# A hybrid diffusion block with a mixture of experts: six row buffers, rows gathered ahead of partial sums, a renumbered ring of weight slots, one transfer per part

## The diff under test

- The ring is renumbered: parts 0 and 1 now go to the slots in the x tile and the arena, parts 2 and 3 to `ahead`, 4 to 6 to the three last slots, 7 and 8 to `raw`. Parts 0 to 5 are asked for during the mixer and the router (before, all nine were). Parts 6 to 8 are asked for after the gathers of the first expert's rows have landed.
- A part is one transfer of 2 MB, 16 KB from each partition's row (before, two transfers of 8 KB a row each); the two `ahead` slots are still filled in halves the first time.
- The constants and the final gains are loaded at the start of the expert stage, before the late parts.
- The rows of expert n+2 are gathered before the partial sums of expert n, from six buffers (before, after them and from five).
- The sums of squares are added by four matmuls of 32 columns each, where one of 128 columns was; roots are two ScalarE operations per expert for all three blocks, where six were, and two VectorE steps more bring in the flags `fin` and `open`.
- The last expert's second layer writes the first layer's PSUM banks, and does not wait for the output of the expert before it to be read.

```diff
-TURNS_OF_X = 5
+TURNS_OF_X, LATE_TURNS = 6, 5
-FIRST_SLOT, X_SLOT = 5, 8
+AHEAD_SLOT, FIRST_SLOT, LAST_EARLY = 2, 4, 6
...
-                load_chunk(sp, a, s.raw[0], s.loaded[0], 0, 0)
...
-                load_part(sp, a, s.x_slot, s.loaded[X_SLOT], X_SLOT)
+                load_part(sp, a, s.x_slot, s.loaded[0], 0)
                 sp.wait_ge(split_low, 3 * NT - 2)
-                load_chunk(sp, a, s.raw[3], s.loaded[1], 0, 3)
-                load_chunk(sp, a, s.late_raw[0], s.loaded[2], 1, 0)
-                load_chunk(sp, a, s.late_raw[1], s.loaded[2], 1, 2)
+                load_part(sp, a, s.late_all, s.loaded[1], 1)
...
                 sp.wait_ge(mixed, NT + 1)
-                for i in range(FIRST_SLOT, X_SLOT):
+                for i in range(FIRST_SLOT, LAST_EARLY):
                     load_part(sp, a, s.last_slots[i - FIRST_SLOT], s.loaded[i], i)
-                sp.wait_ge(added, 2 * NT + 1)
-                load_chunk(sp, a, s.raw[1], s.loaded[0], 0, 2)
-                sp.wait_ge(logits, NT + 1)
-                load_chunk(sp, a, s.raw[2], s.loaded[1], 0, 1)
...
+    src = part_rows(a, i)
+    sp.dma_start(slot.rearrange("p (k n) -> p k n", k=src.shape[1]), src).then_inc(loaded, 16)
...
+def part_rows(a, i):
+
     n, c = part_order()[0][i]
-    for w, j in enumerate(part_chunks(c)):
-        load_chunk(sp, a, slot[:, w * CHUNK:(w + 1) * CHUNK], loaded, n, j)
+    e = expert(n)
+    return a.w_down[e].rearrange("(p k) n -> p k n", p=P) if c == 2 else a.w_gate_up[e][:, 4 * c:4 * c + 4, :]
...
         @block.sync
         def _(sp):
+            for b in range(FIRST_BLOCKS):
+                sp.wait_ge(s.first_gathered[b], 16)
+            sp.wait_ge(gathered[0], 16)
             sp.dma_start(x.consts[:], a.route_c).then_inc(c_in, 16)
             load_slices(sp, x.gate2_slices, a.vec_rows[3:4, :], c_in)
+            load_slices(sp, s.gain_slices, a.g_final, c_in)
             sp.dma_start(s.quads, a.quads).then_inc(c_in, 16)
-            for i in range(SLOTS, len(order)):
-                sp.wait_ge(used, i - SLOTS + 1)
-                if i - SLOTS + 1 == used_by(0, 2):
-                    load_slices(sp, s.gain_slices, a.g_final, s.first_in)
+            for i in range(LAST_EARLY, len(order)):
+                if i >= SLOTS:
+                    sp.wait_ge(used, i - SLOTS + 1)
                 load_part(sp, a, x.slots[i % SLOTS], loaded[i % SLOTS], i)
...
                 pool.wait_ge(x_turned, BLOCKS + n)
+                if n + 2 < NE:
+                    gather_x(n + 2)
                 if n >= NG:
                     gather_z(n)
-                if n + 2 < NE:
-                    gather_x(n + 2)
...
+                act.activation(x.root[:, n % 2, :], squares_sum(n), ACT.Sqrt, scale=1.0 / D, bias=x.eps[:, 0:1]).then_inc(rooted, 1)
+                act.activation(x.half[:, n % 2, :], squares_sum(n), ACT.Identity, scale=-0.5 / D, bias=x.eps[:, 1:2]).then_inc(rooted, 1)
...
+                c.step(tt(r, r, s.fin[:, :, e], ALU.mult))
+                c.step(tt(r, r, s.open[:, :, e], ALU.add))
...
-                pe.matmul(squares_sum(n, k), s.quads, x.ss[:, n % 2, b0:b1], start=True, stop=True).then_inc(summed, 1)
+                for g in range(GROUPS):
+                    last = pe.matmul(squares_sum(n)[quad(g), :], s.quads[:, quad(g)], x.ss[:, n % 2, :], start=True, stop=True)
+                last.then_inc(summed, 1)
...
-                if n >= 1:
+                if 1 <= n < LAST:
                     pe.wait_ge(y_ok, BLOCKS * n)
```

More of the change, by code:

```diff
@@ L1448, in _ @@
                     sp.wait_ge(wo_freed, c + 1)
-                    for w, (e, chunks) in enumerate(((1, (1, 3)), (0, (4, 5)))):
-                        load_chunk(sp, a, s.ahead[:, w, c * CHUNK:(c + 1) * CHUNK], s.loaded[3 + w], e, chunks[c])
+                    for w in range(2):
+                        load_half(sp, a, s.ahead[:, w, c * CHUNK:(c + 1) * CHUNK], s.loaded[AHEAD_SLOT + w], AHEAD_SLOT + w, c)
                 sp.wait_ge(mixed, NT + 1)
-                for i in range(FIRST_SLOT, X_SLOT):
+                for i in range(FIRST_SLOT, LAST_EARLY):
                     load_part(sp, a, s.last_slots[i - FIRST_SLOT], s.loaded[i], i)
-                sp.wait_ge(added, 2 * NT + 1)
-                load_chunk(sp, a, s.raw[1], s.loaded[0], 0, 2)
-                sp.wait_ge(logits, NT + 1)
-                load_chunk(sp, a, s.raw[2], s.loaded[1], 0, 1)
             @block.gpsimd
@@ L1937, in load_part, with load_half, parts_in @@
 def load_part(sp, a, slot, loaded, i):
+    src = part_rows(a, i)
+    sp.dma_start(slot.rearrange("p (k n) -> p k n", k=src.shape[1]), src).then_inc(loaded, 16)
+def load_half(sp, a, chunk, loaded, i, half):
+    src = part_rows(a, i)
+    k = src.shape[1] // 2
+    sp.dma_start(chunk.rearrange("p (k n) -> p k n", k=k), src[:, half * k:(half + 1) * k, :]).then_inc(loaded, 16)
+def part_rows(a, i):
     n, c = part_order()[0][i]
-    for w, j in enumerate(part_chunks(c)):
-        load_chunk(sp, a, slot[:, w * CHUNK:(w + 1) * CHUNK], loaded, n, j)
+    e = expert(n)
+    return a.w_down[e].rearrange("(p k) n -> p k n", p=P) if c == 2 else a.w_gate_up[e][:, 4 * c:4 * c + 4, :]
+def parts_in(i):
+    return 16 * (i // SLOTS + (2 if i % SLOTS in (AHEAD_SLOT, AHEAD_SLOT + 1) else 1))
 def list_rows(dve, c, digits, rowf, wrap, x):
@@ L1963, in __init__ @@
         self.raw = s.raw + s.late_raw
-        self.slots = [s.raw_all[:, 0:2 * CHUNK], s.raw_all[:, 2 * CHUNK:4 * CHUNK], s.late_all]
+        self.slots = [s.x_slot, s.late_all]
         self.slots += [s.ahead[:, w, :] for w in range(2)]
-        self.slots += s.last_slots + [s.x_slot]
+        self.slots += s.last_slots + [s.raw_all[:, 0:2 * CHUNK], s.raw_all[:, 2 * CHUNK:4 * CHUNK]]
         self.silu, self.h = s.silu5, s.h5
@@ L1971, in __init__ @@
         self.h_whole = s.silu5.rearrange("p (k q) -> p k q", k=KE)
+        s.xg += [t.sb(f"rows{m}", [P, BLOCKS, REC])[:] for m in range(LATE_TURNS, TURNS_OF_X)]
         self.consts = t.sb("route_c5", [P, RC])
@@ L2099, in __init__ @@
         self.over_ready, self.over_listed = t.sem("over_ready"), t.sem("over_listed")
-def load_chunk(sp, a, raw, loaded, n, j):
-    load_expert_chunk(sp, a, raw, loaded, expert(n), j)
 def load_expert_chunk(sp, a, raw, loaded, e, j):
@@ L2127, in part_order @@
     return order, {part: i for i, part in enumerate(order)}
-def part_chunks(c):
-    return (4, 5) if c == 2 else (c, c + 2)
 def products(pe, dst, high, low, w_high, w_low, start, stop):
@@ L2161, in main_experts @@
     LAST = NE - 1
-    ROWS_IN = 48 + 16 * (2 + GROUPS)
-    SLICES_IN, GAINS_IN = 144 + 128, 144 + 128 + 16 * GROUPS
+    ROWS_IN = 48 + 16 * (2 + 2 * GROUPS)
+    SLICES_IN = 144 + 128
     CODED, PLACED, LISTED_OK = 4, 4, 3
@@ L2167, in main_experts @@
     gate_up = first_sums.rearrange("p b (w e) -> p b w e", w=2)
-    sums = x.p_layers[:, BLOCKS:2 * BLOCKS, 0:SLICE]
     silu, h = (v[:, 0:BLOCKS * ES].rearrange("p (b e) -> p b e", b=BLOCKS) for v in (x.silu, x.h))
@@ L2174, in used_by, with sums_of, squares_sum @@
         return place[n, c] + 1
-    def rounds(n):
-        return [(0, BLOCKS)]
     def row_of(n, b):
         return s.xg[n % TURNS_OF_X][:, b, 0:SLICE]
-    def squares_sum(n, k):
-        return x.p_layers[:, k, 0:BLOCKS] if n == LAST else x.p_ss[:, n % 2, :]
+    def sums_of(n):
+        return x.p_layers[:, 0:BLOCKS, 0:SLICE] if n == LAST else x.p_layers[:, BLOCKS:2 * BLOCKS, 0:SLICE]
+    def squares_sum(n):
+        return x.p_list[:, 0:BLOCKS] if n == LAST else x.p_ss[:, n % 2, :]
     def gains_of(n):
@@ L2291, in mix_gains, with roots @@
                     act.activation(gains[:, b, :], s.gain_slices, ACT.Identity, scale=s.fin[:, b, e:e + 1], bias=s.open[:, b, e:e + 1]).then_inc(gained, 1)
[L2293 to L2307, removed]
+            def roots(n):
+                act.wait_ge(summed, n + 1)
+                act.activation(x.root[:, n % 2, :], squares_sum(n), ACT.Sqrt, scale=1.0 / D, bias=x.eps[:, 0:1]).then_inc(rooted, 1)
+                act.activation(x.half[:, n % 2, :], squares_sum(n), ACT.Identity, scale=-0.5 / D, bias=x.eps[:, 1:2]).then_inc(rooted, 1)
             act.wait_ge(gained, 1)
+            act.activation(x.scrap[:], x.eps[:, 0:1], ACT.Silu)
             for n in range(NE):
                 if n == 2:
-                    act.wait_ge(s.first_in, GAINS_IN)
+                    act.wait_ge(c_in, ROWS_IN)
                 if n >= 2:
-                    whole(n - 2)
+                    for b in range(BLOCKS):
+                        squares(n - 2, b)
+                    mix_gains(n - 2)
+                    roots(n - 2)
                 act.wait_ge(used, used_by(n, 1))
@@ L2319, in _ @@
             act.activation(x.scrap[:], x.eps[:, 0:1], ACT.Sqrt)
+            mix_gains(LAST - 1)
+            mix_gains(LAST)
             for b in range(BLOCKS):
                 squares(LAST - 1, b)
[L2322 to L2328, removed]
+            roots(LAST - 1)
```

(53 more changed lines are left out.)

## The computation

```python
def hierarchical_moe(h2, w_rg, w_re, w_gate, w_up, w_down):
    ...
    def expert_block(args):
        xb, e = args
        return (jax.nn.silu(xb @ w_gate[e]) * (xb @ w_up[e])) @ w_down[e]
    ...
h2 = modulate(rmsnorm(x, g_norm2[i]), sh2, sc2)
moe = hierarchical_moe(h2.reshape(b * n, d), ...)
x = x + gt2 * moe
...
return rmsnorm(x, g_final)      # x * rsqrt(mean(x*x) + EPS) * g
```

## The kernel as it stood

| what | value |
|---|---|
| median of 3 runs | 1203.05 us (1202.94 to 1203.95) |
| the profiled execution's own time | 1203.64 us |
| its span in the profile | 1201.7 us |
| PE, DVE, ACT, POOL busy | 95%, 58%, 41%, 30% of the span |
| HBM traffic | 315.41 MB read, 35.16 MB written, 292 GB/s over the span |
| mean granted TensorE clock | 0.981 |

### Its profile

How to read it: one execution, slowest core, us unless ns; L and a number is a source line. 1 busy time by engine, 2 the same in 40 slices (tenths; PEclk the granted TensorE clock), 3 DMA queues, 4 the chain that set the end, 5 groups by cost and what they waited for, 6 DMA issues and landing times.

```text
span 1201.7 us, 32579 instructions
## 1 busy us (share of the span) xinstructions
PE 1136.0 (95%) x13840; PEld 829.9 (69%) x13840; DVE 700.8 (58%) x1470; ACT 489.3 (41%) x1068; POOL 361.5 (30%) x418
## 2 busy tenths in 40 slices
PE   4799999999999999999995999999999999999995
PEld 1799988888878887888874655555556555565563
DVE  1765553334187888864466566667566566554644
ACT  3842111121265666642220054445444444533444
POOL 0000000000220000010004436666676666665532
PEclk8899999999999999999997999999999999999998
DMA  9739854444377777455279899999999999999981
GB/s 375 280 129 318 295 191 145 145 149 145 105 243 241 156 173 173 117 169 221 113 255 366 313 397 408 406 409 407 404 409 406 405 408 404 406 405 408 402 360 46
DMA packets 99893, 339.65 MB, mean 283 GB/s; under 512 B 20751, under 2 KB 54311, under 8 KB 72035
## 3 DMA queue, kind: packets, MB, share of 16 engines
q1 hardware_dynamic: 74803, 302.02, 67.2%
q0 software_dynamic: 13248, 21.08, 4.9%
q10 hardware_dynamic: 11696, 14.46, 4.4%
HBM read 315.41 MB, written 35.16 MB: 292 GB/s over the span
## 4 chain that ended last, share of the span: by engine, by line
PE 43%; DMA 11%; DVE 1%; issue 1%; SPq 0%; ACT 0%; POOL 0%; ACTq 0%; POOLq 0%; DVEq 0%
PE p_layers L2489 23%; PE p_layers L2517 11%; DMA x<-in_w_gate_up 3%; DMA arena<-in_w_gate_up 3%; DMA raw<-in_w_down 3%; PE p_y L2137 3%; PE p_y L2138 2%; PE p_y L2139 2%; DMA raw<-in_w_gate_up 2%; PE p_hl L2475 1%; PE p_turn L1826 1%; PE p_turn L1836 1%; SPq L2114 0%; DMA arena<-in_g_final 0%; DVE x L2402 0%
## 5 line engine op out<-in xcount | busy, mean ns | idle before, releaser
L1926 POOL DMA_INDIRECT x<-x_rows,arena x96 | 99.8, 1040 | 96.9 <-DMA out<-x,arena 64.5
L2232 POOL DMA_INDIRECT out<-x,arena x96 | 98.1, 1022 | 100.8 <-DVE x L2402 71.2
L2489 PE MATMUL p_layers<-slot,xt 128*32 128x256 f32 x1920 | 107.6, 380 | 1.2 <-DMA slot<-in_w_gate_up 1.1
L2281 ACT ACTIVATE arena<-x 128x256 f32<-128x256 f32 x96 | 40.0, 417 | 157.5 <-DVE x L2389 144.6
L2137 PE MATMUL p_a<-tokens_high,half_high 128*128 128x512 f32 (+1 forms) x272 | 101.7, 374 | 0.2 <-DVE half_low L715 0.2
L2138 PE MATMUL p_a<-tokens_low,half_high 128*128 128x512 f32 (+1 forms) x272 | 100.9, 371 | 0.0
L2139 PE MATMUL p_a<-tokens_high,half_low 128*128 128x512 f32 (+1 forms) x272 | 100.8, 370 | 0.0
L2216 POOL DMA_INDIRECT x<-out,arena x84 | 90.6, 1078 | 25.6 <-issue 25.6
L2489 PEld LDWEIGHTS p_layers<-slot,xt 128*32 128x32 f32 x1920 | 63.2, 110 | 39.3 <-issue 2.0
L516 POOL MEMSET folds<- 128x2 f32 x1 | 0.1, 102 | 271.5 <-ACT home L680 271.5
L1165 DVE CUSTOM_DVE_ANT_0 prob<-p_s,low_home 128x597 f32<-128x597 f32 (+5 forms) x92 | 65.6, 751 | 20.6 <-PE p_s L1246 14.6
(11 more groups left out here) (412 smaller groups left out, 2655.3 us busy)
## 6 DMA issues: line engine op xcount, KB each, us to landing
slot<-in_w_gate_up SPq DMA_DIRECT2D x40, 1024.0 KB
raw<-in_w_ada SPq DMA_DIRECT2D x24, 1024.0 KB, 7.9
raw<-in_w_gate_up SPq DMA_DIRECT2D x24, 1024.0 KB
arena<-in_w_gate_up SPq DMA_DIRECT2D x22, 1024.0 KB
ahead<-in_w_gate_up SPq DMA_DIRECT2D x22, 1024.0 KB
ahead<-in_w_down SPq DMA_DIRECT2D x22, 1024.0 KB
slot<-in_w_down SPq DMA_DIRECT2D x22, 1024.0 KB
x<-in_w_gate_up SPq DMA_DIRECT2D x20, 1024.0 KB
```

Source lines behind the costliest of these rows:

```text
L1926: pool.indirect_dma_start(s.xg[n % TURNS_OF_X][:, b, :], None, a.x_rows.rearrange("n g r -> (n g) r"), bass.IndirectOffsetOnAxis(ap=s.toke ...
L2232: pool.indirect_dma_start(out_slices, bass.IndirectOffsetOnAxis(ap=s.token[:, b, e:e + 1], axis=0), row_of(n, b), None, bounds_check=GROUP ...
L2489: last = pe.matmul(first_sums[quad(g), b, :], x.xt[n % 2][:, k, b, :], weights[:, r, 2 * g * ES:2 * (g + 1) * ES], start=(k == 0), stop=(k ...
```

## Expected

The prediction took the weight stream, with DMA engines full, to set the end of the matmuls. Head 3 to 4 us, tail 2 to 3 and longer transfers 3 made about 9 us: 1194 us, range 1181 to 1206 us.

## Timing with the edit

New time over old: 0.992, so faster.

| what | before | after |
|---|---|---|
| median | 1202.99 us (1202.19 to 1203.95) | 1193.68 us (1193.10 to 1195.02) |
| ratio, 95% interval | | 0.992 (0.9902 to 0.9938) |
| span of the profiled execution | 1201.7 us | 1193.2 us |
| rate in the stretch of 1000 to 1100 us | 405 GB/s | 415 GB/s |
| first matmul of the experts starts | 655.35 us | 648.98 us |

The change makes the kernel 0.8% faster. The page of the changed kernel: all DMA packets, and the queue that carries the weights.

A forecast was written before the change was run, and what follows sets the result against it.

The forecast's parts named there:

- The weight stream sets the end, and what makes PE faster in mid-stage is given back as waits for weights: Expert stage, 1000 to 1100 us: DMA share 1.02, PE short of work 5.63 us of 100; weights set the matmuls' end.
- The stream gains 3 to 4 us at the head, since PE's earlier start fills most of its hole: Expert stage's head, 650 to 670 us: 4.8 us unused; PE starts 5 us earlier, net gain 3 to 4 us.
- the pause until the gathers have landed: Head of the expert stage: the weight stream pauses until the gathers land, counted against the gain without its own figure.
- the megabyte that is no longer loaded early: Head of the weight stream: 1 MB no longer loaded early, costing 2.6 us at 405 GB/s.
- the mechanism named for the slower side: Saturated weight stream: pause and missing megabyte outweigh the earlier start, waits after 1000 us, 1208 us; slower's chance 0.14.
- The tail gains 2 to 3 us: Kernel's end: last second layer loses its 1.11 us VectorE wait, last two experts four ScalarE operations each; 2 to 3 us.
- Longer transfers give one per cent, of which 3 us count: Weight stream: transfers twice as long may raise the rate one per cent over some 500 us, 5 us, 3 counted.

## Review

### Why the prediction was right, and which of its steps were not

**The cause.** The changed kernel takes 1193.68 us instead of 1202.99 us because each partition's 16 KB of a weight part now travel in one piece instead of two of 8 KB, and this lets it keep an earlier start and a shorter tail. The weight stream fills the DMA engines nearly from the start of the experts to their end, and the longer pieces raise its rate there from 405 to 415 GB/s. With pieces of 8 KB put back and all the rest of the change kept, the kernel took 1205.3 us beside 1203.9 us for the kernel before: no gain at all. With one transfer per part kept and only the gate and up rows cut into 8 KB, it ran at 409 GB/s and took 1202.3 us, so it is the length of the piece and not the size of the transfer.

**Where the time lies.** In the traces PE's first matmul of the experts starts 6.4 us earlier, and the end follows the start of the last second layer after 16.15 instead of 18.91 us. The stretch between takes 528.1 us, as long as before (527.4 us). With the short pieces put back it took 536.5 us, which ate up both gains.

**What the rest of the change is for.** The longer pieces alone, in the kernel before, took 1237.1 us. With them the scattered rows land later, and a kernel with five row buffers waits for each landing in a loop. A sixth buffer brought that to 1211.8 us, the gathers of rows ahead of those of partial sums to 1208.2 us, and what remains of the change (the earlier start, the shorter tail, the roots, the column quarters) to 1193.7 us. Those last four were not taken apart by runs; by the two traces the start is 5.5 us of it, the tail 2.8 us and the stretch between 2.6 us, while the medians lie 14.5 us apart.

**Step by step.**

- *The weight stream sets the end, and what makes PE faster in mid-stage is given back as waits for weights.* Right. The last packet of the weights ended at 1180.7 us in the kernel before and at 1176.3 us in the changed one, 2.1 and 0.8 us before the last second layer started. An expert costs PE 0.4 us less, some 12 us over the stage, and the stretch from the first matmul to the last second layer is no shorter for it; waits for weights grew from 8.3 to 17.9 us, and to 28.9 us with short pieces. But with long pieces the loop of gathered and scattered rows limits nearly as much: with the late weight loads issued earlier the last packet of the weights ended at 1166.6 us, yet the kernel took 1197.7 us. There PE had to wait until 656.2 us for the last rows of the first expert, which landed behind those loads; that this is what cost the time fits the numbers and was not tested by itself.
- *The stream gains 3 to 4 us at the head, since PE's earlier start fills most of its hole.* Wrong. PE did start 6.4 us earlier (5 forecast), but the pause until the gathers have landed left 12.6 us of the stream unused, more than the 4.8 us that were to be filled. The prediction had named the pause, but put a figure only on the megabyte that is no longer loaded early, 2.6 us. At 700 us the changed kernel was 1.76 MB behind the kernel before, so the stream lost some 4 us there (an estimate, at 405 to 415 GB/s). This was the mechanism named for the slower side, at 1208 us; with short pieces the kernel came close to that, at 1205.3 us.
- *The tail gains 2 to 3 us.* Right: 2.8 us from the start of the last expert's second layer to the end.
- *Longer transfers give one per cent, of which 3 us count.* The term that was mis-sized. The rate rose by 2.5%, and inside the change the longer pieces are worth some 11 us (1205.3 less 1193.7 us; by the ratios to the kernel before, 1.0011 and 0.992, it is 10.9 us). In the trace of before every weight of the experts went in pieces of 8 KB, so its rows could not give the size.
- *What was not seen:* that longer pieces delay the small transfers beside them, and that the sixth buffer (25 us beside long pieces) and the order of gathers (some 4 us), to which the sum gave no term, are most of what lies between the loss of 33 us with long pieces alone and the gain of 9 us. The changed kernel with only its sixth buffer taken away was not run.

So the sum of 9 us, 1194 us, met the measurement by luck in its terms: as measured they are some 4 us lost at the head, 2.8 us gained at the tail and 11 us from the longer pieces. A gain put too low and a loss forecast as a gain cancelled.

### What to carry to other kernels

When a stream fills the DMA engines, look at the length of the contiguous piece that goes to each partition, not only at the size of the transfer: going from 8 to 16 KB was still worth 2.5% of the rate here. Then look at the small transfers that share the engines, and at how many buffers stand between a scatter and the gather that reuses its rows, because a faster stream can make them the next limit. A gain at the start or the end of a kernel lasts only if the stream between can keep up. When a change has several parts, try the one that looks best alone before calling the others ballast: here it lost 33 us by itself.

### What the runs showed of the hardware

- **Pieces of 16 KB against 8 KB.** At a full DMA share the rate was 415 GB/s with 16 KB, 409 with two thirds of the bytes in pieces of 8 KB, and 405 with all of them in 8 KB. In the kernel with both lengths a piece of 8 KB took an engine 322 ns and one of 16 KB 627 ns (means from 700 to 1100 us). The Trainium skill, "DMA: Bandwidth & Descriptors", section "Bandwidth", tells to batch transfers to 1 MiB or more for at least 75% of peak. Every weight transfer here was at least 1 MB, so that rule does not tell these runs apart. The section "Why small descriptors are slow (HBM only)" of that page of the Trainium skill gives a fixed cost per packet, and finds joining descriptors into one packet worth it only at 256 B or less. Here the piece itself was made longer, which is another step than that joining, and it still paid at 8 KB.
- **Small transfers land later beside long pieces.** The median time of a gather of partial sums from issue to landing, the last number of a line, from 700 to 1150 us: in the changed kernel with short pieces put back, in the changed kernel with the sums gathered first, and in the kernel before with long pieces, a sixth buffer and the rows gathered first:

```profile
x<-out,arena POOLq DMA_INDIRECT x66, 6.7
```

```profile
x<-out,arena POOLq DMA_INDIRECT x63, 11.4
```

```profile
x<-out,arena POOLq DMA_INDIRECT x63, 16.4
```

The scatters show the same. By the semaphore updates in the traces an expert's last scatter landed 6.6 us after its issue in the kernel before, 6.3 us with short pieces put back, 7.8 us with two thirds of the bytes in short pieces, and 19.0 us in the changed kernel (medians). Why the step from two thirds short to none is so large was not tested.
- **Half the partitions, little more than half the rate.** Transfers over 64 partitions with 16 KB pieces ran at 231 GB/s with a DMA share of 1.02. The same page of the Trainium skill, section "The descriptor swizzle", lists for a transfer over 128 partitions (issued from GpSimd) which partitions each engine writes: engines 0 to 7 the first 64, through every other port. If a transfer over 64 partitions has only those eight of sixteen ports, half of the 435 GB/s of its section "Where 436 GB/s comes from" would be 218 GB/s, an estimate a little below the measured 231. No run here tested that reading.
